# Experts' gate and up as separate chunks of 512 columns, left-over visits in pairs, and one transfer per weight chunk

## The diff under test

For the first ten of an expert's eleven 256-column units, a chunk now holds 512 columns of gate alone or of up alone: a block is two chunks of gate and then two of up, and one bank of PSUM each takes gate and up of a tile. The eleventh unit keeps the old chunk. The gated product is turned in six steps, up to four transposes in a step, where there were eleven of two. Left-over rows are visited after every second chunk, for the two chunks ahead, and their gated product is turned by one transpose per block in place of eight small matmuls per two blocks. The next expert's gathered rows are turned in two visits of four transposes; the left-over rows are turned at the start of an expert that has them. The shape with up to 64 left-over rows is gone. Each weight chunk, in all stages, comes by one transfer, other than chunks that still hold gate and up side by side.

```diff
-SHAPES = [(1, 0, 0), (1, 0, 1), (1, 1, 0), (2, 0, 0), (3, 0, 0)]
+SHAPES = [(1, 0), (1, 1), (2, 0), (3, 0)]
...
             kind, l, j = STREAM[n]
             b, h = divmod(j, 2)
...
+                if j < LAST_BLOCK * 4:
+                    part = j % 4
+                    o = D_FF * (part // 2) + 512 * (j // 4)
+                    return rows(w_moe_gu[0, l, 512 * (part % 2):512 * (part % 2) + 512, o:o + 512], 4)
...
-            return [v[:, 2 * q:2 * q + 1, :], v[:, 2 * q + 1:2 * q + 2, :]], 2
...
+            return v[:, 2 * q:2 * q + 2, :], 2
...
+        def split_load(n):
+
+            kind, l, j = STREAM[n]
+            return kind == "ffn" and j < N_GU or kind == "exp" and 4 * LAST_BLOCK <= j < N_GU
+
+        def landed(n):
+
+            return 16 * sum(2 if split_load(m) else 1 for m in range(n % RING, n + 1, RING))
...
-        REST_BANK = 3
+        REST_BANK = 1
+        REST_TURN = [5, 5, 5, 5, 2, 3]
+        REST_AT = 512
+        GATHER_AT = {4: 0, 6: 1}
+        TURN_AT = {4 * b + 5: b for b in range(LAST_BLOCK)}
...
+        def turn_steps(T, b):
+
+            n = {1: 4, 2: 2, 3: 1}[T]
+            out = []
+            for i in range(0, ktiles(b), n):
+                bank = 6 + b % 2 if T == 1 else 6 + i // n % 2
+                out.append((bank, range(4 * b + i, 4 * b + min(i + n, ktiles(b)))))
+            return out
...
-                for to, of in zip(raw_parts(n % RING, k), src):
-                    sp.dma_start(to, of).then_inc(s_raw[n % RING], 16)
+                if split_load(n):
+                    to = raw_view(n % RING, 4)
+                    sp.dma_start(to[:, :, 0:256], src[0]).then_inc(s_raw[n % RING], 16)
+                    sp.dma_start(to[:, :, 256:512], src[1]).then_inc(s_raw[n % RING], 16)
+                else:
+                    sp.dma_start(raw_view(n % RING, k), src).then_inc(s_raw[n % RING], 16)
...
-                if e + 2 < NE:
-                    pool.wait_ge(s_ga, KT * (e + 2))
-                    rows_of(e + 2)
...
+                if e + 2 < NE:
+                    pool.wait_ge(s_ga, KT * (e + 2))
+                    pool.wait_ge(s_more, KT * (e + 2))
+                    rows_of(e + 2)
...
+            def gathered(e, i):
+
+                act.wait_ge(s_ga, KT * e + 4 * i + 4)
+                act.activation(xhi[:, 4 * i:4 * i + 4, 0:P], gathered_banks(i), ACT.Copy).then_inc(s_ghi, 4)
...
+                def silu(b):
+
+                    act.wait_ge(s_pe, n0 + gate_done(b) + 1)
+                    if b:
+                        act.wait_ge(s_ht, FK * k + 4 * b)
...
+                def mult(b):
+
+                    dve.wait_ge(s_sg, GU_B * k + units(b))
+                    dve.wait_ge(s_pe, n0 + up_done(b) + 1)
+                    for t in range(T):
+                        bank, o = up_bank(T, t, b)
+                        g = gated_part(T, t, b)
...
-            def gathered(e, kt):
-
-                if kt == 0:
...
+            def more(T, quarter, e):
+
+                if T + quarter == 1:
+                    pe.sem_inc(s_more, KT)
+                    return
+                pe.wait_ge(s_glo, KT * (e + 1))
+                for kt in range(KT):
+                    rows = slice(P * kt, P * kt + P)
+                    if quarter:
+                        out = ps[:, 7, QUARTER * kt:QUARTER * kt + QUARTER]
+                        if e:
+                            ins = pe.transpose(out, hx[0:QUARTER, 1, rows], ident[0:QUARTER, 0:QUARTER])
+                    else:
+                        if kt >= 2:
+                            pe.wait_ge(s_mored, KT * e + kt - 1)
+                        out = ps[:, 6 + kt % 2, 0:P * (T - 1)]
+                        for t in range(1, T) if e else ():
+                            ins = pe.transpose(out[:, P * (t - 1):P * t], hx[:, t, rows], ident[:, :])
+                    if e == 0:
+                        w = QUARTER if quarter else P * (T - 1)
+                        for t in range(NT):
+                            ins = pe.matmul(out, f[:, t, rows], pick[:, t, P:P + w], start=(t == 0), stop=(t == NT - 1))
+                    ins.then_inc(s_more, 1)
+
+            def gathered(e, i):
+
+                if i == 0:
                     pe.wait_ge(s_hx, 16 * NT * e)
-                if kt >= 2:
-                    pe.wait_ge(s_glo, KT * e + kt - 1)
-                for t in range(NT):
-                    ins = pe.transpose(ps[:, 6 + kt % 2, P * t:P * t + P], hx[:, t, P * kt:P * kt + P], ident[:, :])
-                ins.then_inc(s_ga, 1)
...
+                def turn(b):
+
+                    pe.wait_ge(s_pm, GU_B * k + units(b))
+                    steps = turn_steps(T, b)
+                    for bank, kts in steps:
+                        if T == 1 and b >= 2:
+                            pe.wait_ge(s_hlo, FK * k + 4 * (b - 1))
+                        elif T == 2 and b:
+                            pe.wait_ge(s_hlo, FK * k + 4 * b)
+                        elif T == 3 and kts.start >= 2:
+                            pe.wait_ge(s_hlo, FK * k + kts.start - 1)
+                        for i, kt in enumerate(kts):
+                            o = P * (kt - 4 * b)
+                            for t in range(T):
+                                ins = pe.transpose(ps[:, bank, P * (T * i + t):P * (T * i + t) + P],
+                                                   gated_part(T, t, b)[:, o:o + P], ident[:, :])
+                        if not quarter:
...
+                        return
+                    if b:
+                        pe.wait_ge(s_hlo, FK * k + 4 * b)
+                    w = rest_width(b)
+                    left = gated[:, REST_AT:REST_AT + w]
+                    if w == P:
+                        ins = pe.transpose(ps[:, REST_TURN[b], 0:P], left, ident[:, :])
+                    else:
+                        for r in range(2):
+                            ins = pe.matmul(ps[64 * r:64 * r + 64, REST_TURN[b], 0:2 * QUARTER]
+                                            .rearrange("p (i n) -> p i n", i=2), left,
+                                            ident[:, :].rearrange("p (i r n) -> p i r n", i=2, r=2)[:, :, r, :],
+                                            start=True, stop=True)
+                    ins.then_inc(s_ht, ktiles(b))
+
...
+                def rest_gate_up(c, weights):
+
+                    b, part = divmod(c, 4)
+                    w = rest_width(b)
+                    out = ps[:, 2 + b % 2, w * (part // 2):w * (part // 2) + w] if b < LAST_BLOCK else ps[:, 2 + b % 2, 0:P]
+                    for kk in range(4):
+                        kt = 4 * (part % 2) + kk
+                        for i, v in enumerate(weights):
+                            for j in range(4):
+                                o, m = out[QUARTER * j:QUARTER * j + QUARTER, :], v[:, kk, w * j:w * j + w]
+                                if b == LAST_BLOCK:
+                                    o = o.rearrange("p (a n) -> p a n", a=2)
+                                    m = v[:, kk, :].rearrange("p (a n) -> p a n", a=2)[:, :, w * j:w * j + w]
+                                ins = pe.matmul(o, xsum[:, kt, P:P + QUARTER], m,
+                                                start=(kt == 0 and i == 0), stop=(kt == KT - 1 and i == len(weights) - 1))
+                    return ins
+
+                def rest_split(c):
+
+                    if c == 0:
+                        pe.wait_ge(s_mored, KT * (e + 1))
+                        if e:
+                            pe.wait_ge(s_ye, NT * e)
+                    pe.wait_ge(s_lo, NTH[n0 + c] + 1)
+                    return rest_gate_up(c, [v.bitcast(F32) for v in halves(n0 + c, 4)])
+
+                def rest(c):
+
+                    if c >= N_FFN:
+                        return
+                    n = n0 + c
+                    pe.wait_ge(s_raw[n % RING], landed(n))
+                    if c < N_GU:
+                        b = c // 4
+                        if c % 4 == 0 and b >= 2:
+                            pe.wait_ge(s_pm, GU_B * k + units(b - 2))
+                        ins = rest_gate_up(c, [raw[n % RING][:, :].rearrange("p (k n) -> p k n", k=4)])
+                    else:
+                        q = c - N_GU
+                        if q == 0:
+                            pe.wait_ge(s_pm, GU_B * k + units(LAST_BLOCK - 1))
+                        pe.wait_ge(s_hlo, FK * k + 2 * q + 2)
+                        w = raw[n % RING][:, :].rearrange("p (k n) -> p k n", k=2)
+                        for i in range(2):
+                            kt = 2 * q + i
+                            for j in range(4):
+                                ins = pe.matmul(ps[QUARTER * j:QUARTER * j + QUARTER, REST_BANK, 0:256],
+                                                hsum[:, kt, P:P + QUARTER], w[:, i, 256 * j:256 * j + 256],
+                                                start=(kt == 0), stop=(kt == FK - 1))
```

(193 more changed lines are left out.)

293 lines of the change are left out of this document (99 added, 194 removed).

## The computation

```python
def swiglu(x, w_gu, w_d):
    g, u = jnp.split(x @ w_gu, 2, axis=-1)
    return (jax.nn.silu(g) * u) @ w_d

def moe_swiglu(x, w_router, w_gu, w_d):          # D_FF = 2816, N_EXPERTS = 8, TOP_K = 2
    t = x.reshape(-1, D_MODEL)
    logits = (t @ w_router).astype(jnp.float32)
    top_v, top_i = lax.top_k(logits, TOP_K)
    gates = jax.nn.softmax(top_v, axis=-1)
    combine = jnp.sum(jax.nn.one_hot(top_i, N_EXPERTS, dtype=jnp.float32) * gates[..., None], axis=-2)
    out = jnp.zeros_like(t)
    for e in range(N_EXPERTS):
        out = out + combine[:, e:e + 1] * swiglu(t, w_gu[e], w_d[e])
    return out.reshape(x.shape)
```

## Where the time went without the edit

| | |
|---|---|
| time, median of 3 (lowest to highest) | 1667.14 us (1666.4 to 1667.16) |
| profiled execution, its time / its span | 1673.29 us / 1671.6 us |
| TensorE (PE) busy, share of the span | 1608.5 us, 96% |
| VectorE (DVE) busy | 1067.3 us, 64% |
| ScalarE (ACT) busy | 899.3 us, 54% |
| chain that ended last | PE 89%, DVE 4%, DMA 4%, issue 1%, ACT 1%, SPq 1% |
| read from memory | 418.56 MB |

### One profiled run, no edit

How to read it: one execution, slowest core, us unless ns; L and a number is a source line. 1 busy time by engine, 2 the same in 40 slices (tenths; PEclk the granted TensorE clock), 3 DMA queues, 4 the chain that set the end, 5 groups by cost and what they waited for, 6 DMA issues and landing times.

```text
span 1671.6 us, 25256 instructions
## 1 busy us (share of the span) xinstructions
PE 1608.5 (96%) x10330; PEld 1240.5 (74%) x10330; DVE 1067.3 (64%) x1188; ACT 899.3 (54%) x1106; POOL 162.9 (10%) x180
## 2 busy tenths in 40 slices
PE   6999999999999999999999999999999989999994
PEld 3677777777777777777787877878887877767762
DVE  2436663433322655567988889898888856665665
ACT  2435462332222455456777777777777745554553
POOL 2400000000000400003020110202011020001011
PEclk9999999999999999999999999999999999999997
DMA  9972326666573563329999999999999987777771
GB/s 334 331 283 89 98 101 207 223 217 208 202 287 116 158 205 111 95 78 309 375 351 357 376 348 373 346 376 357 357 376 349 384 259 233 238 256 245 242 258 66
DMA packets 296686, 425.08 MB, mean 254 GB/s; under 512 B 21986, under 2 KB 226786, under 8 KB 296448
## 3 DMA queue, kind: packets, MB, share of 16 engines
q1 hardware_dynamic: 282368, 397.99, 70.5%
q0 software_dynamic: 13056, 22.71, 4.5%
q10 hardware_dynamic: 1136, 2.64, 0.4%
HBM read 418.56 MB, written 22.41 MB: 264 GB/s over the span
## 4 chain that ended last, share of the span: by engine, by line
PE 89%; DVE 4%; DMA 4%; issue 1%; ACT 1%; SPq 1%; POOL 0%; DVEq 0%; POOLq 0%; ACTq 0%
PE ps L1506 25%; PE ps L1508 24%; PE ps L1507 24%; PE ps L1895 3%; PE ps L1555 2%; PE ps L1870 2%; DMA raw<-in_w_in_dram 1%; PE ps L1915 1%; DMA raw<-in_w_moe_gu_dram 1%; PE ps L2050 1%; DVE wlo L1014 1%; SPq L493 1%; PE ps L1671 1%; ACT whi L709 1%; PE ps L1702 1%
## 5 line engine op out<-in xcount | busy, mean ns | idle before, releaser
L1014 DVE TENSOR_TENSOR wlo<-raw,whi 128x2048 fp32r<-128x2048 f32 x327 | 747.8, 2292 | 340.7 <-ACT whi L709 227.3
L709 ACT ACTIVATE whi<-raw 128x2048 fp32r<-128x2048 f32 x327 | 626.8, 1919 | 353.9 <-DMA raw<-in_w_ffn_gu_dram 119.8
L1506 PE MATMUL ps<-whi,xhi 128*128 128x512 f32 (+1 forms) x1352 | 544.2, 403 | 7.6 <-issue 2.7
L1508 PE MATMUL ps<-whi,xlo 128*128 128x512 f32 (+1 forms) x1352 | 523.6, 387 | 0.0
L1507 PE MATMUL ps<-wlo,xhi 128*128 128x512 f32 (+1 forms) x1352 | 523.6, 387 | 0.0
L1506 PEld LDWEIGHTS ps<-whi,xhi 128*128 128x128 f32 x1352 | 254.3, 188 | 83.7 <-issue 19.2
L1508 PEld LDWEIGHTS ps<-whi,xlo 128*128 128x128 f32 x1352 | 254.4, 188 | 53.5
L1507 PEld LDWEIGHTS ps<-wlo,xhi 128*128 128x128 f32 x1352 | 255.0, 189 | 45.6 <-issue 0.5
L1506 PE MATMUL ps<-whi,hhi 128*128 128x512 f32 x484 | 198.5, 410 | 2.6 <-DVE wlo L1014 2.6
L1508 PE MATMUL ps<-whi,hlo 128*128 128x512 f32 x484 | 190.5, 394 | 0.0
L1507 PE MATMUL ps<-wlo,hhi 128*128 128x512 f32 x484 | 190.3, 393 | 0.0
(11 more groups left out here) (234 smaller groups left out, 1133.1 us busy)
## 6 DMA issues: line engine op xcount, KB each, us to landing
raw<-in_w_moe_gu_dram SPq DMA_DIRECT2D x352, 512.0 KB
raw<-in_w_moe_d_dram SPq DMA_DIRECT2D x176, 512.0 KB
raw<-in_w_ada_dram SPq DMA_DIRECT2D x96, 512.0 KB
raw<-in_w_in_dram SPq DMA_DIRECT2D x44, 512.0 KB
raw<-in_w_ffn_gu_dram SPq DMA_DIRECT2D x44, 512.0 KB
raw<-in_w_ffn_d_dram SPq DMA_DIRECT2D x22, 512.0 KB
raw<-in_w_out_dram SPq DMA_DIRECT2D x16, 512.0 KB
bias<-rpb_rows POOLq DMA_DIRECT2D x32, 96.0 KB, 5.1
```

What stands on the lines that cost most here:

```text
L709: act.activation(whi[m % SPL][:, :], raw[n % RING][:, :], ACT.Copy).then_inc(s_hi, 1)
L1014: dve.tensor_tensor(wlo[n % RING][:, :], raw[n % RING][:, :], whi[NTH[n] % SPL][:, :].bitcast(F32), ALU.subtract).then_inc(s_lo, 1)
L1506: pe.matmul(out, a_hi, w_hi, start=start, stop=False)
L1508: return pe.matmul(out, a_lo, w_hi, start=False, stop=stop)
```

## Forecast, written ahead of the run

The prediction took TensorE's own work alone to bound the expert stage. Savings 12.6 + 3 + 15.6 + 6 - 1 = 36 us, less 4 for new waits, gave 1667 - 32 = 1635 us, range 1619 to 1653.

## Timing with the edit

Change in run time: -3.1%.

The changed kernel takes 1614.59 us (median of 5, 1613.19 to 1615.08) beside 1666.42 us for the kernel before: ratio 0.9687, 95% interval 0.9672 to 0.9701.

The account below looks back on a forecast made before the run.

Parts of the forecast that it names:

- nothing but TensorE's own work sets the pace: Expert stage: TensorE busy 40.00 of 40.00 us, so what the change takes off it counts directly.
- TensorE never waits for the transfers: Weight transfers: assumed never to hold TensorE up, so single transfers would change nothing.
- the window that the forecast rested on: Expert stage, 40 us of profile: TensorE busy 40.00, VectorE 36.26, transfer engines at 377 GB/s.
- the visits' 2.2 us per expert: Experts' TensorE interruptions: gather visits 1.8 us less and turns of the gated product 0.4 us less an expert.
- One transfer in place of two: Weight chunks: single transfers change nothing while TensorE never waits for them.
- gather visits: Gathered rows' transposes: eight visits at 0.33 us become two at 0.4 each; 1.8 us an expert, 12.6 for seven.
- turns with left-over rows: Two experts with left-over rows: eleven turns at 0.98 us become six of about 0.5; 7.8 an expert, 15.6 both.
- Turns without left-over rows: Gated product: eleven visits of two transposes become six of four; 0.4 us an expert, 3 in all.
- The copy of the left-over rows at an expert's start: Experts with left-over rows: the copy takes 1 us back from the gain.
- Pairing: Left-over visits: 16 visits' entry and exit dropped at 0.2 us each; 3 us an expert, 6 for both.
- The 4 us given back for single buffers: Gate, up and gated block, now one buffer each: new waits cost 4 us of the gain.
- The rival that the forecast named: VectorE's weight halves 0.2 us late at 264 expert chunks: 53 us outweigh 36, about 1684 us; chance of slower 0.06.

## Afterwards

### Why the prediction was wrong

The forecast was 32 us off the time, by counting what is taken off TensorE; 52 came. The main cause of the miss: the change also lengthens the rows of gate and up from 1 kB to 2 kB, and short rows had set the pace of the six experts without left-over rows. With short rows put back into the changed kernel it took 1636.45 us in place of 1614.59. With long rows alone, in a kernel that keeps the old visits and leaves the experts' right result out, it took 1655.09 us, 12 less than the kernel before. Counted in that order, rows first, the rows bring 12 us and the visits about 40, so some 8 of the 20 us missed lie in terms of the visits that were too small or left out.

**The step that failed: "nothing but TensorE's own work sets the pace", and with it that TensorE never waits for the transfers.** Matmuls filled TensorE's time (40.00 of 40.00 us), but they overlap: one lasts 0.39 us in the profile and the next starts 0.23 us after it. So a weight load that comes late (the step by which TensorE takes in a 128x128 operand before a matmul) stretches the distance between two starts and leaves hardly an idle gap. In the kernel before, in the second expert:

```profile
863.44 0.39 PE L1508 MATMUL ps<-whi,xlo 128*128 128x512 f32 x1
863.85 0.19 PEld L1506 LDWEIGHTS ps<-whi,xhi 128*128 128x128 f32 x1 [0.44 <-DVE wlo L1014]
863.85 0.50 PE L1506 MATMUL ps<-whi,xhi 128*128 128x512 f32 x1
...
864.18 0.39 PE L1507 MATMUL ps<-wlo,xhi 128*128 128x512 f32 x1
```

The weight load waited 0.44 us for VectorE's half of a chunk (the remainder `wlo`, made after ScalarE's rounded half), and the two steps took 0.41 and 0.33 us. Over the second to the sixth expert weight loads waited 10.5 us in 30 waits for VectorE's half, the matmuls themselves 1.2 us in one; VectorE waited for ScalarE, and ScalarE 50.0 us for transfers. After the change the weight loads' waits for that half are 1.9 us, and with long rows alone 1.8. The rate in gate and up was 351 GB/s before and 380 after; the window that the forecast rested on showed 377, because most of it held transfers of the down projection, whose rows are longer. A look at one stage alone, and at weight loads and ScalarE beside TensorE, would have shown a second limit.

The Trainium skill, "Perfetto Trace Analysis", section "Identifying the Most-Contended Engine", holds that the busy share of matmuls is not a good measure of how near TensorE is to its limit and points to the share of the peak arithmetic rate and the busy share of weight loads instead. The trace agrees: in the fourth expert matmuls were busy 97.32 of 97.36 us before and 93.58 of 93.58 after, and weight loads 78.09 and then 77.16, which is 80% and 82%.

**The two limits were coupled.** An expert without left-over rows took 97.36 us before and 93.58 after, in the profiled executions. With the new visits and short rows it took 97.65: TensorE's saved time went into waiting for weights. With the old visits and long rows it took 95.81. So the visits' 2.2 us per expert in the forecast's sum were worth nothing with short rows and 2.23 with long ones. That this agrees so closely is in part luck, since the turns in that sum came to next to nothing (below). Over the whole time, new visits with short rows make the kernel 32 us faster, long rows with old visits 12, both 52; the last 7 to 8 us come only from the two together. That the first number equals the forecast is chance: in the forecast about 13 us were to come from the six experts and about 23 from the two others, less 4 for new waits, and with short rows nearly all came from the two others: from the start of the seventh expert to the first matmul behind the eighth it is 298.9 us before and 265.0 with new visits and short rows.

**One transfer in place of two:** right in its effect. With two transfers per chunk again and the long rows kept, the changed kernel took 1614.24 us. The Trainium skill, "DMA: Bandwidth & Descriptors", section "Rules for kernel authors", asks for at least 1 MiB per transfer for the most bandwidth. No run here shows a gain from that: transfers of 512 kB and of 1 MB gave 1614.24 and 1614.59 us, in a kernel whose ring has six buffers and whose pace the transfers no longer set.

**The length of the rows** is what counted. The Trainium skill, again "DMA: Bandwidth & Descriptors", section "Why small descriptors are slow (HBM only)", gives each packet a fixed overhead of about 3 cycles beside one for every 32 bytes. As an estimate from that page of the Trainium skill, rows of 2 kB would be faster than rows of 1 kB by 35/32 over 67/64, 4.5%. The trace agrees in the direction only: 351 to 380 GB/s is 8%, and perhaps more without TensorE's use, which may set the rate after the change. The runs show that the shorter rows are slower, not why.

**The prices of gather visits and of turns with left-over rows: right.** Gather visits: eight of 0.33 us became two of 0.44, and with eight visits of three transposes put back the kernel took 1630.38 us, 13.5 to 15.8 more for a forecast of 12.6. Turns with left-over rows: 0.98 became 0.55 for a forecast of 0.5.

**Turns without left-over rows: next to nothing.** The forecast had 0.4 us an expert, 3 in all, for six turns in place of eleven. On the timeline a turn of two transposes costs 0.23 us (in the kernel before 869.19 to 869.88, less two steps) and one of four 0.44 (in the changed kernel 1056.35 to 1057.25). So eleven of two are 2.5 us, and five of four with one of two 2.4.

**The copy of the left-over rows at an expert's start: a little more than forecast.** On TensorE, the step from the last product of one expert to the first of the next went from 1.46 to 2.68 us at the seventh expert and from 0.22 to 0.92 at the eighth, 1.9 us together for a forecast of 1.

**Pairing: undersized.** The forecast had 0.2 us for each of 16 visits saved, 3 us an expert. A pair costs 2.08 us where two single visits cost 2.40, so 0.32. Thirteen visits put back into each of the two experts gave 1623.19 us, 7.5 to 8.6 more, or 0.29 to 0.33 each. At 0.32 the 14 visits that the change saves behind the first visits are 4.5 us an expert.

**A term that was missing: the first two chunks of an expert with left-over rows.** In the last expert of the kernel before, the first two left-over visits reach from these products to these:

```profile
1498.83 0.39 PE L1508 MATMUL ps<-whi,xlo 128*128 128x512 f32 x1
1500.50 0.42 PE L1895 MATMUL ps<-whi,xsum 128*32 128x128 f32 x8 [1.29 <-DVE xsum L1217]
...
1506.36 0.40 PE L1507 MATMUL ps<-wlo,xhi 128*128 128x512 f32 x1
...
1508.67 0.39 PE L1508 MATMUL ps<-whi,xlo 128*128 128x512 f32 x1
...
1513.74 0.39 PE L1507 MATMUL ps<-wlo,xhi 128*128 128x512 f32 x1
```

That is 7.53 + 5.07 less 0.92, 11.68 us, with a wait for VectorE's packing and several gaps in it. In the changed kernel the same products stand in one visit:

```profile
1457.28 0.39 PE L1587 MATMUL ps<-whi,xlo 128*128 128x512 f32 x1
...
1463.54 0.39 PE L1586 MATMUL ps<-wlo,xhi 128*128 128x512 f32 x1
```

6.26 - 0.46 = 5.80 us. The other expert with left-over rows went from 9.43 to 5.58. Together this is 9.7 us in the profiled executions. Why these first visits were slow was not settled: with long rows and the old visits they took 7.86 and 7.26, with short rows and the new visits 5.99 and 5.80, so either part removes much of it, and no run changed the first chunk alone. The profiled execution of the kernel before took 1673.29 us, some 6 more than the timed ones, so part of these waits, or of others in that trace, may be its own.

**The 4 us given back for single buffers did not come.** After the change the weight loads wait 1.9 us for VectorE's half in the second to the sixth expert in place of 10.5, and neither they nor the matmuls show a wait for the engines that empty the banks, so one buffer each for gate, up and the gated block cost nothing that shows. The rival that the forecast named, VectorE's halves made late by the single buffers, was the right mechanism in the wrong kernel: halves came late before the change, from slow transfers, and no longer after it.

### What to carry to other kernels

A TensorE that is busy all the time can still be held by its weights: look at the waits of its weight loads, and follow them back through the engines that prepare the chunks to the transfers, in one stage at a time. When a change alters the shape of a chunk, count the length of its rows in memory as well as its bytes. Where two limits lie close together, price each part of a change with the other limit in place; the parts here gave 32 and 12 us alone and 52 together.

### What the runs showed of the hardware that was not expected

Rows of 1 kB moved at 351 to 354 GB/s in gate and up and rows of 2 kB at 380, with the same bytes. The number of transfers for a chunk, one or two, made no difference. When the kernel goes over to another shape of expert, engines stand still for some microseconds with nothing that the profile names as a reason. VectorE's first instruction of the seventh expert came after 4.67 us of such "issue" before the change and after 2.32 in the changed kernel; with short rows put back into the changed kernel it was 4.46, with long rows in the old one 3.06. The cause was not looked for.
